# Moving the attention scans of VectorE by one unit in a fused mixer-and-MLP layer on eight cores

**Trace summary.** The page is one execution under the profiler, slowest core; times in us unless marked ns, Lnnn a source line. Parts: engine busy times, 40 slices in busy tenths (PEclk is TensorE's granted clock), DMA queues, the critical chain, the costliest instruction groups (busy, mean ns, idle before and its releaser), DMA issues.

```text
span 1200.9 us, 20316 instructions; the slowest of 8 cores (1187.2 to 1200.9 us)
## 1 busy us (share of the span) xinstructions
PE 1040.4 (87%) x6352; PEld 480.3 (40%) x6352; DVE 680.8 (57%) x897; ACT 585.9 (49%) x1064; POOL 403.1 (34%) x431
## 2 busy tenths in 40 slices
PE   1898686899899888789999998896999998969996
PEld 1444233344344433344444443443444443434442
DVE  2336687657965466478696546664666563243301
ACT  3556444465465445456656544446655643263211
POOL 0133343232334455323333445550233553200003
PEclk9999898899999989899999998997999989979999
DMA  9823494868564827933756373462232303924441
GB/s 238 215 54 80 102 197 79 281 121 183 120 131 102 190 69 238 233 128 110 206 135 183 64 183 115 150 230 104 86 127 70 142 29 120 301 112 125 156 141 70
DMA packets 29864, 171.65 MB, mean 143 GB/s; under 512 B 4288, under 2 KB 4288, under 8 KB 16192
## 3 DMA queue, kind: packets, MB, share of 16 engines
q1 hardware_dynamic: 23184, 129.32, 31.4%
q0 software_dynamic: 6576, 41.03, 20.3%
HBM read 173.62 MB, written 37.75 MB: 176 GB/s over the span
## 4 chain that ended last, share of the span: by engine, by line
PE 62%; DVE 14%; DMA 9%; issue 8%; ACT 5%; POOL 1%; DVEq 1%; SPq 1%; POOLq 0%; ACTq 0%
PE pd L485 16%; PE pd L490 15%; PE pd L467 7%; PE pd L456 6%; PE pt L421 4%; DVE RR L725 4%; DMA WS<-w_down 3%; PE pd L475 3%; PE po L435 3%; PE pz L410 3%; DMA WS<-w_gb 2%; PE pd L480 2%; DMA WS<-wbf 2%; PE pd L459 2%; DMA ATB<-x 1%
## 5 line engine op out<-in xcount | busy, mean ns | idle before, releaser
L725 DVE TENSOR_TENSOR_SCAN RR<-pz,RR,MSK 128x512 f32<-128x512 f32 x192 | 235.6, 1269 | 114.0 <-ACT pz L542 112.9
L829 POOL TENSOR_TENSOR AA<-RR 128x1024 bf16<-128x1024 f32 (+3 forms) x160 | 265.4, 1659 | 7.8 <-DVE RR L725 2.4
L485 PE MATMUL pd<-H,WS 128*128 128x512 bf16 x1024 | 237.8, 389 | 9.8 <-ACT H L571 5.2
L490 PE MATMUL pd<-WS,ATB 128*128 128x512 bf16 x1024 | 239.2, 388 | 5.8 <-DMA WS<-w_down 5.8
L542 ACT ACTIVATE pz<-pz 128x512 f32<-128x512 f32 (+3 forms) x320 | 151.4, 514 | 137.1 <-PE pz L410 137.1
L485 PEld LDWEIGHTS pd<-H,WS 128*128 128x128 bf16 x1024 | 98.1, 100 | 131.8 <-issue 24.4
L549 ACT ACTIVATE AS<-pt 128x1024 bf16<-128x1024 bf16 (+3 forms) x160 | 143.9, 899 | 5.4 <-PE pt L421 5.3
L490 PEld LDWEIGHTS pd<-WS,ATB 128*128 128x128 bf16 x1024 | 96.9, 99 | 123.7 <-issue 16.2
L784 DVE TENSOR_TENSOR ATB<-pd,HB 128x512 bf16<-128x512 f32 x128 | 87.2, 687 | 103.4 <-ACT HB L605 98.5
L605 ACT ACTIVATE HB<-pd 128x512 f32<-128x512 f32 x128 | 76.5, 597 | 142.0 <-PE pd L485 126.5
L467 PE MATMUL pd<-HT,WS 128*128 128x512 bf16 x512 | 127.3, 403 | 16.9 <-DMA WS<-w_gb 11.5
(11 more groups left out here) (102 smaller groups left out, 949.7 us busy)
## 6 DMA issues: line engine op xcount, KB each, us to landing
WS<-wbf SPq DMA_DIRECT2D x54, 1024.0 KB, 6.0
wbf<-WS SPq DMA_DIRECT2D x22, 1024.0 KB, 10.1
WS<-wbf SPq DMA_DIRECT2D x20, 768.0 KB, 5.9
WS<-w_up POOLq DMA_DIRECT2D x12, 1024.0 KB, 11.2
WS<-w_down POOLq DMA_DIRECT2D x12, 1024.0 KB, 10.7
WS<-w_gb POOLq DMA_DIRECT2D x12, 768.0 KB, 8.9
X<-x SPq DMA_DIRECT2D x16, 512.0 KB, 9.8
out<-X SPq DMA_DIRECT2D x16, 512.0 KB, 8.4
```

Source lines behind the costliest of these rows:

```text
L485: i = e.matmul(bank(u), wblk(u, 8 * (a % 4) + k), H2[:, k, :], start=k == 0, stop=k == 7)
L490: i = e.matmul(bank(u), AT[:, 8 * (j % 4) + f, a * 128:(a + 1) * 128], wblk(u, 4 * f, 512), start=j % 4 == 0 and f == 0, stop=j % 4 == 3 a ...
L725: e.tensor_tensor_scan(out=r[:, hd, c0 + 1:513], data0=PZ[(2 * n + hd) % 3][:, c0:512], data1=MSK[:, 0:512 - c0], initial=1.0 if t["diag"] ...
L829: e.tensor_tensor(out=AA[n % 3][:, :, c0:512], in0=r[:, :, c0:512], in1=r[:, :, c0 + 1:513], op=ALU.subtract).then_inc(su_d, 1)
```

**Old kernel.**

- median of the timed runs: 1200.73 us
- profiled execution: 1202.44 us
- span of its slowest core: 1200.9 us
- PE busy, of the span: 1040.4 us, 87%
- DVE busy: 680.8 us, 57%
- ACT busy: 585.9 us, 49%
- POOL busy: 403.1 us, 34%
- mean granted clock of that core: 0.948
- chain that ended last: PE 62%, DVE 14%, DMA 9%, issue 8%, ACT 5%

**Task.**

```python
h = rmsnorm(x, g_pre_mix)
u_pool, q, k, v = split(h @ w_in)                 # 512 channels each, 8 heads of 64
y_pool = multiscale_pool(u_pool, w_pool_mix, pool_scale) @ w_br_pool
# stick-breaking attention, strictly causal, per head and per 128 queries:
z = q @ k.T * 64 ** -0.5
log_1mb = where(mask, log_sigmoid(-z), 0)
tail = cumsum(log_1mb, reverse=True) - log_1mb
attn = where(mask, exp(log_sigmoid(z) + tail), 0)
y_sb = (attn @ v) @ w_br_sb
gates = sigmoid(h @ w_gate + b_gate)
m = (gates[..., :1024] * y_pool + gates[..., 1024:] * y_sb) @ w_out
x = x + rmsnorm(m, g_post_mix)
h2 = rmsnorm(x, g_pre_mlp)
x = x + rmsnorm(square(relu(h2 @ w_up)) @ w_down, g_post_mlp)   # 4096 hidden channels
```

**Change tried.** A second list, `SCANS`, holds for every unit how many steps VectorE has scanned behind it. Where the next unit is UP, BP, BS or O, the list lags by one unit, so that VectorE does the next unit's own instruction (its product or scaling out of PSUM) first, and the scans of the slot after that. TensorE, ScalarE and GpSimd keep `SLOTS`. A slot whose next unit is of another kind (GA, GB, DN, PM, T1, T2 or an input projection) keeps its place. No instruction is added or taken away.

```diff
 SLOTS = _slots()
+
+SCANS = [SLOTS[n - 1] if n + 1 < len(UNITS) and UNITS[n + 1][0] in ("UP", "BP", "BS", "O") else SLOTS[n] for n in range(len(UNITS))]
...
-                for m in range(SLOTS[n - 1] if n else 0, SLOTS[n]):
+                for m in range(SCANS[n - 1] if n else 0, SCANS[n]):
                     attend(m)
```

**Effect.** The kernel now needs 4.2% more time.

The change made the kernel slower: 1252.86 us (median) against 1202.35 us for the kernel before in the same session, a ratio of 1.0416 (95% interval 1.0398 to 1.0434). Two of the five executions after and one of the five before fell in a slower state of the chip, and the ratio leaves them out. The profiled execution has a span of 1250.7 us on its slowest core, core 2. Busy times hardly moved (PE 1053.4 us against 1040.4 us, DVE 677.5 us, ACT 587.3 us, POOL 404.4 us): the same work has more gaps between its pieces.

A forecast was written before the change was run, and what follows sets the result against it. TensorE, busy 87% of the span, was taken to set the end. Losses in block 2, blocks 1 and 0, and BP, BS and O, less some absorbed by weight waits, summed to about +21 us: 1222 us, between 1206 and 1238.

The forecast's parts named there:

- The mechanism and its price: Scores after a moved scan: TensorE stalls 1.1 us with slots two UP units apart, about 3 us at one, nothing at three.
- about 8 slots in each UP stretch: By the kernel's cost table, an UP stretch holds 13 or 14 slots in 32 units, about 8 two units apart or less.
- the forecast of about 10 us: Block 2's UP stretch: it loses about 10 us to TensorE's stalls for moved scans.
- The halves of blocks 0 and 1 without pooling: UP stretches of blocks 1 and 0, half without pooling: a loss of about 5 us each.
- the halves with pooling: UP stretches of blocks 1 and 0, half where VectorE also does pooling: a loss of 0 to 3 us each.
- the order matters little: Where pooling keeps VectorE full, the order of its product and scans was said to matter little; 0 to 3 us per half.
- BP, BS and O: Units with some slots four or five units apart: 0 to 4 us lost in all, partly through a later merged tile.
- Help from waits for weights: Blocks 0 and 1: waits for weights absorb some microseconds of the loss.
- The gain on the other side: TensorE and ScalarE waited only 4.3 + 15.4 us for products, bounding the gain, most of it where pooling keeps VectorE full.

**Why the time rose by 50 us where 21 were predicted.**

**The main cause, outright.** TensorE makes the next slot's scores only when the first scan of the slot before is done, because the program gives the scores three PSUM banks. The change put that scan behind the next UP unit's product, and that product has to wait for the unit's own matmuls and relu. So the scan can no longer run beside these matmuls, and where the next slot's scores come one or two UP units later, TensorE idles for it. Its wait for scans ahead of the scores went from 39.1 to 80.3 us. With only those 23 of the 55 moved slots changed whose next slot is one or two UP units on, the kernel took 1241.4 us against 1203.33 us, 38 of the 50 us; with the 18 changed whose next slot is three or more units on, 1208.91 us.

**The mechanism and its price were right.** The prediction said a stall of 1.1 us where slots are two UP units apart, about 3 us where they are one apart, none at three. The trace after shows 1.15 us, 2.88 us and, away from the pooling, none. It counted about 8 slots in each UP stretch that are two units apart or less; there are 9, 7 and 7. In block 2, which has no pooling beside it, the forecast of about 10 us met 11.5 us. The halves of blocks 0 and 1 without pooling were put at 5 us each; on core 2 they grew by about 5.4 us (its last five slots) and about 2 us.

**The term that failed: the halves with pooling.** In the first half of the UP stretches of blocks 0 and 1 VectorE also does the pooling of a later block, ahead of the products. The prediction gave 0 to 3 us to each of these two halves, since VectorE would be full there and its order would matter little. With the slots of these halves moved alone the kernel took 1224.24 us, 21 us more, and the two UP stretches grew by 10.0 and 10.3 us.

VectorE was indeed full there: on core 2 it was busy for 50.90 of 54.70 us and 42.25 of 46.30 us before, and for 46.76 of 65.50 us and 41.27 of 54.00 us after. The step that failed is from full to "the order matters little". What VectorE waited for the relu in each of these halves, core 2, before and after (block 0: 270.3 to 325 us before, 274.5 to 340 us after; block 1: 578.7 to 625 us before, 602 to 656 us after):

```profile
DVE ATB L784 <- ACT HB L605: 0.5, 2, 0.2
...
DVE ATB L786 <- ACT HB L607: 14.9, 10, 3.9
```

```profile
DVE ATB L784 <- ACT HB L605: 0.8, 2, 0.6
...
DVE ATB L786 <- ACT HB L607: 9.8, 6, 5.2
```

Before, VectorE nearly always had work that was ready, its scans among it, while TensorE ran the next unit. After, the scan stands behind a product that waits for that unit, and TensorE's next scores, with all units behind them, wait for the scan. The two engines then take turns, and VectorE loses the very fullness that the prediction counted on. The slots pay much the same price as elsewhere: from one slot's scores to the next (medians of the eight cores) the time grew by 2.6 to 3.8 us where the next slot is one unit on, against 2.9 us outside the pooling; where it is two on, six of eight grew by 0.9 to 1.9 us and two shrank by 1.0 and 1.3 us, against 0.7 to 1.2 us outside. The pooling itself did not get longer on the whole: VectorE's busy time fell from 69.88 to 65.69 us in block 0's UP stretch and from 65.44 to 63.85 us in block 1's.

The longest of these stalls, in the timeline of core 2 after the change (start us, us, engine, line; in brackets the idle time before and what ended it):

```profile
617.52 1.89 POOL L831 TENSOR_TENSOR AA<-RR 128x1024 bf16<-128x1024 f32 x1
617.66 2.32 DVE L700 TENSOR_TENSOR YP<-OT 128x525 f32<-128x525 f32 x1
...
620.22 0.69 DVE L786 TENSOR_TENSOR ATB<-pd,HB 128x512 bf16<-128x512 f32 x1 [0.24 <-DVE YP L700]
620.83 0.68 DVE L706 SCALAR_TENSOR_TENSOR ATB<-YP,ATB 128x512 bf16<-128x512 f32 x1
621.75 0.69 DVE L786 TENSOR_TENSOR ATB<-pd,HB 128x512 bf16<-128x512 f32 x1 [0.24 <-DVE ATB L706]
622.36 2.45 DVE L727 TENSOR_TENSOR_SCAN RR<-pz,RR,MSK 128x512 f32<-128x512 f32 x2
...
623.78 0.40 PE L412 MATMUL pz<-KT,QT 64*128 64x256 bf16 x2 [4.14 <-DVE RR L727]
```

VectorE works nearly without a pause from 617.66 on, and still TensorE idles 4.14 us; before the change the scores of this slot waited 0.39 us. Two things add up. The scan is now the last of five instructions and not the third, and the two put ahead of it take 1.53 us (620.83 to 622.36). And the pooling addition took 2.32 us and not 1.01, since GpSimd's subtraction had just begun: with this scan in its old place and only the slots moved whose next slot is three or more units on, the same scores waited 2.61 us. A busy engine is not one whose order is free.

**A term that was not in the sum: the clock.** The prediction put nothing for it. On core 2 TensorE ran at its lower level for some microseconds behind five of the six waits of 2.83 us and more in the three UP stretches, and behind one of the two of almost 2 us. Behind one wait of 2.88 us 24 matmuls took 7.60 us in a window whose granted clock is 0.51; behind another of 2.88 us 24 took 5.35 us, as at the full clock. The clock of the three UP stretches of that core fell from 0.96, 1.00 and 1.00 to 0.94, 0.95 and 0.96. From this an estimate: 0.02, 0.05 and 0.04 of stretches of 101, 94 and 83 us are about 10 us of lost clock. It follows the stalls and was not tried by itself, so this share is read from the trace alone. The Trainium skill, "TensorE: Matmul & The Clock Gate", Part 1, says that the clock follows how busy the engine has been recently; the trace agrees for most of the long stalls (0.51 after 2.88 us of idling), while the stretch with stalls of 1.15 us kept 0.98.

**BP, BS and O.** Said to lose 0 to 4 us, since their slots are four or five units apart; moved alone they cost 5.8 us (1209.14 us). This was nearly right. These pieces, 40.7 us in the UP stretches and 5.8 us here, leave about 4 of the 50.5 us without a place.

**Help from waits for weights.** The prediction let these waits absorb some microseconds. They did not shrink: 11.5 and 5.8 us before for `w_gb` and `w_down`, 11.9 and 5.4 us after. The stalls delay the release of weight buffers too, so the loads start later with everything else; this last sentence is argued, not tried.

**The gain on the other side** was real and small: ScalarE's wait for products fell from 15.4 to 5.4 us and TensorE's from 4.3 to 0.4 us. The prediction had named this as the bound of the gain.

**What to carry to other kernels.**

On an engine that works in order, look at what an instruction waits for before another is put behind it: work that is ready (here the scan) placed behind work that waits for another engine (here a product that waits for matmuls and relu) inherits that wait, and hands it on to whoever waits for it. Price such a move at the distance to its next reader, unit by unit, and price it also where the engine is full: it is full only as long as ready work is not put behind work that waits. Add what a stall does to TensorE's clock, and look for the same bubble repeating: the Trainium skill, "Perfetto Trace Analysis", Optimization Strategy, says that consistent bubbles can mean that there is not enough SBUF or PSUM for the next tile. The trace agrees in so far as TensorE's repeated 1.15 us are a wait for the scan that frees one of the three banks of the scores; a fourth bank was not tried.

**What was not expected of the hardware.**

A pooling addition of VectorE (128 x 525, f32) took 2.32 and 2.33 us where it began just behind a GpSimd subtraction that reads the same memory, and 1.01 us where it overlapped only that subtraction's last 0.44 us (593.16 to 591.71 + 1.89). Each time it ended 0.57 us after the subtraction did (617.52 + 1.89 = 619.41 against 619.98, for one), as if it had waited for it and then run. The Trainium skill, "SBUF — State Buffer", section "SBUF: two separate sides", states this for a VectorE instruction with two SBUF inputs, as here, against a GpSimd instruction that reads SBUF: the two engines share a pair of ports as an exclusive lock, which whoever starts first holds for the whole instruction. The trace agrees, with the 0.57 us each time. So moving a scan changed when GpSimd starts, and with it the length of another VectorE instruction: with only the slots moved whose next slot is three or more UP units on, this one coincidence made up more than half of what turned a wait of 0.39 us into 2.61 us (1.32 of 2.22 us).
